# Three chunks of a causal convolution turned by DMA transposes instead of TensorE, in a three-layer kernel on one core

**Trace summary.** How to read it: one execution, slowest core, us unless ns; L and a number is a source line. 1 busy time by engine, 2 the same in 40 slices (tenths; PEclk the granted TensorE clock), 3 DMA queues, 4 the chain that set the end, 5 groups by cost and what they waited for, 6 DMA issues and landing times.

```text
span 3110.4 us, 37341 instructions
## 1 busy us (share of the span) xinstructions
PE 3097.9 (100%) x14652; PEld 2570.7 (83%) x14652; DVE 1989.5 (64%) x2290; ACT 1557.4 (50%) x2157; POOL 265.6 (9%) x330
## 2 busy tenths in 40 slices
PE   9999999999999999999999999999999999999999
PEld 8788888888888888888888888888888888888887
DVE  6787765656565768676665655668885555555455
ACT  6666543434444669554443434564455443444344
POOL 0000000000000020011820007820000000000000
PEclk9999999999999999999999999999999999999999
DMA  7655676767667556666675766767655766666674
GB/s 246 169 163 172 189 220 193 217 199 205 208 201 225 171 181 190 212 195 212 195 221 184 221 200 223 250 219 228 198 156 176 213 201 202 200 200 209 190 210 155
DMA packets 416944, 623.64 MB, mean 201 GB/s; under 512 B 121169, under 2 KB 132865, under 8 KB 416769
## 3 DMA queue, kind: packets, MB, share of 16 engines
q1 hardware_dynamic: 411376, 614.62, 64.3%
q10 hardware_dynamic: 5392, 6.64, 0.7%
HBM read 587.09 MB, written 11.01 MB: 192 GB/s over the span
## 4 chain that ended last, share of the span: by engine, by line
PE 95%; DVE 2%; ACT 2%; issue 1%; DMA 0%; SPq 0%; ACTq 0%
PE pair L2337 31%; PE pair L2339 30%; PE pair L2338 30%; DVE lo L1437 1%; PE turn_ps L2368 1%; ACT hi L701 0%; PE pair L2768 0%; PE misc_ps L2674 0%; DVE xt_hl L1795 0%; DMA raw<-in_even_w_in 0%; PE misc_ps L2688 0%; DMA turned_bytes<-tmp 0%; PE pair L2657 0%; PE pair L2659 0%; PE pair L2658 0%
## 5 line engine op out<-in xcount | busy, mean ns | idle before, releaser
L1437 DVE TENSOR_TENSOR lo<-raw,hi 128x1024 fp32r<-128x1024 f32 x1084 | 1337.9, 1247 | 711.5 <-ACT hi L701 699.0
L701 ACT ACTIVATE hi<-raw 128x1024 fp32r<-128x1024 f32 x1084 | 1128.9, 1057 | 867.7 <-PE pair L2339 855.5
L2337 PE MATMUL pair<-hi,xt_hl 128*128 128x512 f32 (+1 forms) x2780 | 1089.6, 392 | 2.6 <-DVE lo L1437 1.3
L2339 PE MATMUL pair<-lo,xt_hl 128*128 128x512 f32 (+1 forms) x2780 | 1079.5, 388 | 0.0
L2338 PE MATMUL pair<-hi,xt_hl 128*128 128x512 f32 (+1 forms) x2780 | 1078.8, 388 | 0.0
L2337 PEld LDWEIGHTS pair<-hi,xt_hl 128*128 128x128 f32 x2780 | 522.1, 188 | 114.5 <-issue 2.5
L2339 PEld LDWEIGHTS pair<-lo,xt_hl 128*128 128x128 f32 x2780 | 521.9, 188 | 108.7
L2338 PEld LDWEIGHTS pair<-hi,xt_hl 128*128 128x128 f32 x2780 | 522.4, 188 | 103.6
L2337 PE MATMUL pair<-hi,ht_h 128*128 128x512 f32 x1504 | 586.4, 390 | 0.1
L2339 PE MATMUL pair<-lo,ht_h 128*128 128x512 f32 x1504 | 585.2, 389 | 0.0
L2338 PE MATMUL pair<-hi,ht_l 128*128 128x512 f32 x1504 | 585.2, 389 | 0.0
(11 more groups left out here) (344 smaller groups left out, 1700.0 us busy)
## 6 DMA issues: line engine op xcount, KB each, us to landing
raw<-in_mlp_w SPq DMA_DIRECT2D x512, 512.0 KB, 4.4
raw<-in_w_gate SPq DMA_DIRECT2D x88, 512.0 KB, 4.4
raw<-in_w_up SPq DMA_DIRECT2D x88, 512.0 KB, 4.0
raw<-in_w_down SPq DMA_DIRECT2D x88, 512.0 KB, 4.4
raw<-in_even_w_in SPq DMA_DIRECT2D x68, 512.0 KB, 4.4
raw<-in_odd_w_in SPq DMA_DIRECT2D x64, 512.0 KB, 4.0
raw<-in_w_in SPq DMA_DIRECT2D x64, 512.0 KB, 4.6
raw<-in_even_w_out SPq DMA_DIRECT2D x32, 512.0 KB, 4.1
```

Of the source, the lines that this page charges most:

```text
L701: nc.scalar.activation(hi[:, r], raw[:, slot], ACT.Copy).then_inc(sems["hi_ready"], 1)
L1437: nc.vector.tensor_tensor(lo[:, r], raw[:, slot], hi[:, r].bitcast(F32), ALU.subtract).then_inc(sems["lo_ready"], 1)
L2337: nc.tensor.matmul(to, xh[:, t0 + k, tok], h[:, k], start=s, stop=False)
L2339: mm = nc.tensor.matmul(to, xh[:, t0 + k, tok], l[:, k], start=False, stop=e)
```

**Starting point.**

| | us |
|---|---|
| median of 3 runs (3112.09 to 3113.0) | 3112.25 |
| the profiled execution | 3112.18 |
| its span, first to last instruction | 3110.4 |

**Task.**

```python
def rglru_mixer(h, w_in, conv_w, conv_b, gate_w, gate_b, lru_lambda, w_out):
    proj = h @ w_in
    y_branch, x_branch = jnp.split(proj, 2, axis=-1)
    y_branch = jax.nn.gelu(y_branch)
    xc = causal_depthwise_conv(x_branch, conv_w, conv_b)      # 4 taps
    xb = xc.reshape(B, S, LRU_BLOCKS, LRU_BLOCK_DIM)
    gates = jnp.einsum('bsnd,gnde->gbsne', xb, gate_w) + gate_b[:, None, None]
    r = jax.nn.sigmoid(gates[0]); i = jax.nn.sigmoid(gates[1])
    log_a = -LRU_C * r * jax.nn.softplus(-lru_lambda)
    a = jnp.exp(log_a)
    u = jnp.sqrt(-jnp.expm1(2.0 * log_a)) * (i * xc)
    ...                                                       # h[t] = a[t] h[t-1] + u[t]
    return (hs * y_branch) @ w_out
```

**Change tried.** X1, X2 and X3 become `apart` chunks with destination -1. Their transposes are issued by `gates` on SP, behind the two loads of a gate stage, since the gate stage's loads follow the chunk in which the turn happens.

```diff
@@ Sync.gates
                 for g in range(2):
                     self.unit(w_gates[:, g, 4 * c:4 * c + 4], 2 * P)
+                if self.apart[0] is not None:
+                    self.bytes_turn(self.apart[0])
+                    self.apart = None, self.apart[1]
 
@@ model
             for c in range(4):
-                prev = e.chunk("copy", (w_odd_in, 0, D + c * CH), x=XT, prev=prev, to=("conv", 4 * c), constant=c == 1,
+                prev = e.chunk("copy", (w_odd_in, 0, D + c * CH), x=XT, prev=prev, to=("conv", 4 * c), constant=c == 1, n=-1, apart=c > 0,
                                lead=Lead("post", C_PRE_MIX + KT, 4, *XT) if c == 0 else None,
                                gate=c - 2 if c >= 2 else None)
```

**After the run.** The edit cost 0.54% of the run time.

The changed kernel took 3128.95 us, the median of six runs (3127.39 to 3130.87), the kernel before 3112.28. The ratio is 1.0054 with a 95% interval of 1.0043 to 1.0065: 16.7 us slower, forecast 14.2. The profiled execution took 3128.54 us, with a span of 3126.6 us, 16.2 longer than before.

What follows compares the result with a forecast made beforehand. PE (TensorE), busy in the whole span, was taken to bound the kernel. Gates 1, gates 2, gates 3, vanished staging wait and clock: 2.9 + 2.9 + 7.1 - 0.4 + 1.7 = 14.2 us, on 3112.2 giving 3126.4; range 3118.0 to 3131.5.

Steps and rivals of the forecast that it cites:

- The sign: Whole kernel: the change makes it slower, chance 0.87.
- The three chains: X2, X3 and Y0: longer conversion chains delay gates 1, 2 and 3 by 2.9, 2.9 and 7.1 us.
- The contention step: X2, X3, Y0: GpSimd's first pass holds DVE's remainder of U6, its second pass holds the join of the bytes.
- join isn't held: Rival: the join's copies get in ahead of or beside GpSimd's second pass; 3120.2 us, chance 0.22.
- The decay's term: Y0: ACT's decay, 5.6 us, stands between first tap and G; gates 3 begin 7.1 us later in all.
- The landing: Turned chunks: a transpose lands 3.8 to 6.7 us from issue, ahead of the join's turn, at no cost.
- The limit of some 11 us: X2: landing costs nothing up to some 11 us from issue; beyond that each us moves the split by one.
- The clock's term: Gates 3: TensorE's clock falls in the long wait, costing 1.7 us more; rival that it stays up, 0.20.
- For the 2.5 us waits I take nothing: Ahead of gates 1 and 2: no clock cost counted for the waits of some 2.5 us.

Runs made afterwards that it cites:

- the run with early bytes: The changed kernel with SyncE issuing the transposes ahead of the gate stage's two loads, nothing else: 3130.1 us.
- the run without the passes: The changed kernel with GpSimd's two passes of X2, X3 and Y0 made to wait until the next gate stage has begun on TensorE: 3125.1 us.
- the second profile: The changed kernel run and profiled once more, unedited: 3129.1 us.

**Why the prediction came out as it did.**

- **The sign and the mechanism held.** The three chains grew as told, and most of the time went where the sum put it: 2.95, 3.01 and 7.34 us against 2.9, 2.9 and 7.1. The waits were 2.24 us before gates 1 (2.6 told) and 6.64 before gates 3 (nearly 7), with 1.16 for U7 (1.2).
- **The contention step held.** Without the passes the remainder and the join took 1.23 and 1.39 us in place of 2.67 and 3.57. The rule from the Trainium skill, *SBUF — State Buffer*, *Who interferes with whom*, agrees with these rows. The rival "join isn't held" falls by the run with early bytes: DVE's order decides, not the landing.
- **The decay's term held**, by the run that moved it: 3.3 us of the wait went with it.
- **The landing was mis-sized.** "A transpose lands 3.8 to 6.7 us from its issue" was read from transposes that stand elsewhere in the queue; right behind the two gate loads it took 7.3 to 8.9 in the first profile and 6.4 to 8.0 in the second. The limit of some 11 us held, so it cost nothing here; but in X3 the bytes came 1.7 us ahead of the second pass's end (1131.1; 1129.58 + 3.26 = 1132.84), where the sum thought of 4 or more. In the run without the passes the landing became the bound.
- **The clock's term was right in size for gates 3** (+1.85 and +2.2 in two profiles; 1.7 told), in part by luck: it was carried over from the start of the kernel, while what the stage lost hung on how long the lower clock reached into it, 4.0 us in the first profile and 4.9 in the second. **It was wrong where it stood at nothing.** "For the 2.5 us waits I take nothing" failed: behind waits of 2.2 to 3.3 us the clock was low in some executions, at 1.5 us each. That can account for part of the spread of the changed kernel's runs, 3.5 us, against 0.9 in the runs of before beside them; it isn't shown run by run. It isn't what the first profile has over the forecast: there no short wait was followed by the lower clock, and the excess is the third block's. The Trainium skill's clock page, *TensorE: Matmul & The Clock Gate*, section *Part 1*, is borne out on the fall after idleness (granted 0.50 behind the wait of 6.64 us); that 2.2 us can be enough, and not each time, is what these runs add.
- **What the sum didn't have:** 2.17 us in the third block, 2.1 in the run with the transposes ahead alone, 0.9 in the second profile, 0.3 in the profile with the decay moved. The same three chunks are turned by DMA in all four, so it isn't a fixed price of them; its cause stays open.

**What to carry to other kernels.**

Work that is taken off the bounding engine is worth its own length at most (0.89 us here), while the engine that takes it over pays in latency for each step of the new chain, so before moving it find which wait ends last at the consumer and how much slack is there. Look at which engines hold the new steps up, as GpSimd's passes held VectorE's copies here, and at what each queue holds ahead of them: a landing read at one place of a queue isn't the landing at another. And a new wait on TensorE costs more than its length when the clock drops in it or right behind it.

**What the runs showed of the hardware.**

- The granted clock fell from the 2.4 GHz level to the 1.2 GHz one behind seven of eleven TensorE waits of 2.22 to 2.27 us, in some executions of a program and not in others, and in or behind all eight of 2.7 to 6.7 us. About 1.5 us were lost behind waits up to 4.5 us, 1.85 to 2.5 behind those of 6.0 to 6.7.
- A DMA transpose issued right behind two 512 KB gate loads held SP for 4.3 to 5.7 us and landed after 6.4 to 8.9 us in two profiles of the changed kernel; issued ahead of them, in the run with that edit alone, SP was held 1.5 to 1.6 us and it landed after 3.6 to 4.5.
- A plain matmul of float32 128x128 stands in the trace as two instructions of 0.113 us each, 0.227 in all (10.43 us for 46).
- VectorE's remainder of a unit (1.23 us alone) took 2.57 to 2.67 us beside GpSimd's first pass in the changed kernel, and the pair of byte copies (1.39 alone) 2.96 to 3.58 beside the second; each ended 1.1 to 1.3 us behind the pass.
